# Weights requested one phase ahead in six places, and Y stores moved from ScalarE to SyncE in the RWKV scan

### What does this kernel compute?

```python
def wkv_scan(r, logw, k, v, a, b, s0):
    def step(s, inp):
        r_t, lw_t, k_t, v_t, a_t, b_t = inp
        sa = jnp.einsum('dbhij,dbhj->dbhi', s, a_t)
        s = s * jnp.exp(lw_t)[..., None, :] + sa[..., None] * b_t[..., None, :] + v_t[..., None] * k_t[..., None, :]
        return s, jnp.einsum('dbhij,dbhj->dbhi', s, r_t)
...
# the other phases that the change touches begin with a norm and then a product:
split_mixer_inputs(modulate(rmsnorm(x, g_mix[l]), sh1, sc1) @ w_in[l])       # mixer
jax.nn.sigmoid((hf @ router_w).astype(jnp.float32))                          # router
jnp.einsum('btd,ndr->nbtr', xw, w1)                                          # RWKV heads, low rank
p = h @ w_in                                                                 # latents (mla_project)
kv = (rmsnorm_2(kv_c, kv_norm_g) @ w_kvb)                                    # attention
d_x = (o * jax.nn.silu(g_x)) @ w_out                                         # last projection
```

### What does the change do?

`phase` takes semaphores that were made outside it. Six phases get their first weights from an `ahead` call in the norm phase, or other phase, that runs before them: the mixer (three of its ring), the router (its weights, bias and the shared expert), the RWKV heads (low-rank weights and the first pair of projections), the latents, the attention (first two pairs of `w_kvb`) and the last projection (its first half, issued when the last pair of heads is being transposed). Buffers are placed so that they are free at that time. In the scan SyncE issues the second half of a unit first, then its values, then Y stores, which were ScalarE's; the identities are preset from a narrow constant in wide copies; ScalarE clears one half of `RV`; the first unit's products alternate between two pairs of banks; and in the last chunk VectorE masks the next unit's products ahead of the state.

```diff
-def phase(nc, names):
+def phase(nc, names, before=None):
...
-        signals = by_name
+        signals = {**by_name, **(before or {})}
+        handles = list(signals.values())
...
+        if ahead:
+            @block.sync
+            def _(sp):
+                ahead(sp)
...
+def load_mixer(K, I, sp, W, n):
+    off, cols = MIXER_LOADS[n]
+    w = I["w_in"][0].rearrange("(k p) n -> p k n", p=P)
+    sp.dma_start(K.wring[:, n % RING, :, 0:cols], w[:, :, off:off + cols]).then_inc(W[f"w_in{n % RING}"], 16)
...
+                    norm_turn(K, range(NT), K.mods[:, 0, 0, :, :], K.mods[:, 0, 1, :, :], inv,
+                              ahead=lambda sp: [load_mixer(K, I, sp, W, n) for n in range(RING)])
...
+            norm_turn(K, range(JC, NT), K.mods[:, 1, 0, :, :], K.mods[:, 1, 1, :, :], K.inv,
+                      ahead=lambda sp: load_router(I, sp, R, rw, bias, Wb, shared))
...
+            norm_turn(K, range(NT), K.next_mods[:, 0, :, :], K.next_mods[:, 1, :, :], K.inv,
+                      ahead=lambda sp: load_heads(I, sp, H, E, wr, w2))
...
+                norm_turn(K, range(NT), K.mods[:, 0, 0, :, :], K.mods[:, 0, 1, :, :], K.inv,
+                          ahead=lambda sp: load_latents(I, sp, N, ws, gate_weights(pool_)))
...
+        # mla_latents
+        @block.sync
+        def _(sp):
+            for p in range(2):
+                load_values(K, I, sp, A, p)
...
+            # attention, SyncE, at its end
+            sp.wait_ge(S["turned"], 2 * NT * (PAIRS - 1))
+            load_out(I["mla_w_out_2"][0], sp, L, out_weights(pool_), 0)
...
+        # rwkv_scan
+        scb = lambda u, k: (SAB, SB) if u == 0 and k % 2 else (0, 1)
...
+            def values(u):
+                j = units[u][2]
+                if u < 2:
+                    sp.wait_ge(S[f"clr{u}"], 1)
+                else:
+                    sp.wait_ge(S["y_mm"], CH * (u - 1))
+                for ch in range(CH):
+                    v = rw[V_, j * P + ch * RC:j * P + (ch + 1) * RC, :].rearrange("t (h n) -> t h n", n=HD)
+                    for p in range(2):
+                        sp.dma_start(RV[vside[p], u % 2, ch, p::2, :], v[:, p::2, :]).then_inc(v_in[u % 2], 16)
+
+            def store(u, q):
+                d, j, b = units[u][1], units[u][2], (CH * u + q) // 2
+                sp.wait_ge(S["y_out"], b + 1)
+                for m in range(2):
+                    t0 = j * P + chunk(u, q - 1 + m) * RC
+                    for hg in range(2):
+                        at = (2 * m + hg) * RC
+                        sp.dma_start(Y[d, t0:t0 + RC, hg * 512:(hg + 1) * 512], yb[at:at + RC, b % 2, :])\
+                            .then_inc(y_st[b % 2], 16)
+
+            sp.dma_start(eye[:, :], I["consts"][:, EYE_COL:ALL_COLS]).then_inc(S["eye_in"], 16)
+            load(0, 0)
             sp.dma_start(mk[:, :, :], I["consts"][:, PAIR_COL:LANE_COL].rearrange("p (d n) -> p d n", d=2))\
                 .then_inc(S["masks_in"], 16)
             for u in range(N):
-                load(u, 0)
                 load(u, 1)
+                values(u)
+                if u >= 2:
+                    store(u - 2, CH - 1)
+                if u + 1 < N:
+                    load(u + 1, 0)
+                if u:
+                    store(u - 1, CH // 2 - 1)
...
                     if u == 0 and half:
-                        pool.wait_ge(S["preset"], 4)
-                        pool.memset(RV[:, 0, :, :, :], 0.0).then_inc(S["zeroed"], 1)
-                        pool.memset(RV[:, 1, :, :, :], 0.0).then_inc(S["zeroed"], 1)
+                        pool.memset(RV[:, 1, :, :, :], 0.0).then_inc(S["clr1"], 1)
...
-            for p, part in enumerate((E_, O_)):
-                ident = K.ident[part, part]
-                wide = ident.unsqueeze(1).broadcast_to([HD, CH, HD])
-                for k in range(CT):
-                    a = dve.tensor_copy(RI[part, k, :, RC:W], wide)
...
+            dve.wait_ge(S["eye_in"], 16)
+            dve.tensor_copy(every(RI[:, :, :, :])[:, :, RC:W], wide(slice(0, P))).then_inc(S["preset"], 1)
+            dve.tensor_copy(every(KI[E_, :, :, :])[:, :, 0:HD], wide(E_)).then_inc(S["preset"], 1)
+            dve.tensor_copy(every(KI[O_, :, :, :])[:, :, RC:W], wide(O_)).then_inc(S["preset"], 1)
...
-                    if u >= 0:
+                    if u >= 0 and q < CH - 1:
                         state(u, q)
                     if u + 1 < N:
                         scores(u + 1, 2 * q + 1)
+                    if u >= 0 and q == CH - 1:
+                        state(u, q)
...
                 act.activation(yb[:, b % 2, :], K.bank[YB][:, :], ACT.Copy).then_inc(S["y_out"], 1)
-                act.wait_ge(S["y_out"], b + 1)
-                for m in range(2):
-                    t0 = j * P + chunk(u, q - 1 + m) * RC
-                    for hg in range(2):
-                        at = (2 * m + hg) * RC
-                        act.dma_start(Y[d, t0:t0 + RC, hg * 512:(hg + 1) * 512], yb[at:at + RC, b % 2, :])\
-                            .then_inc(y_st[b % 2], 16)
...
+            act.wait_ge(S["eye_in"], 16)
+            left(0)
+            act.activation(RV[:, 0, :, :, :].rearrange("p c h n -> p (c h) n"),
+                           K.zeros[:, 0:HD].unsqueeze(1).broadcast_to([P, CH * H2, HD]), ACT.Copy).then_inc(S["clr0"], 1)
...
+                    if u < 0 and q == 1:
+                        left(1)
```

More of the change, by code:

```diff
@@ L106 @@
 FUTURE_COL = LANE_COL + RC * RC
[L107 removed]
+EYE_COL = FUTURE_COL + 2 * (P // RC) * (RC + 1)
+ALL_COLS = EYE_COL + 64
 def constants():
@@ L405, in _, with norm_turn @@
                         K.mods[:, 0, 1, :, :], K.mods[:, 0, 0, :, :], S["c_out"])
-def norm_turn(K, tiles, gain, shift, known=None):
+def norm_turn(K, tiles, gain, shift, known=None, ahead=None):
     nc = K.nc
@@ L415, in norm_turn @@
     with ExitStack() as c, phase(nc, names) as (block, S):
[L416 to L419, removed]
+        if known is None:
+            junk = c.enter_context(sbuf(nc, "norm_junk", [P, D], F32))
+            ssq, rms, inv = (c.enter_context(sbuf(nc, "norm_" + n, [P, NT], F32)) for n in ("ssq", "rms", "inv"))
         xn = c.enter_context(sbuf(nc, "norm_xn", [P, 2, D], F32))
@@ L488, with mixer_inputs @@
 UC, UX = TC + 2 * (TAPS // 2), TX + 2 * (TAPS // 2)
-def mixer_inputs(K, I, C, zT, cfa, cfs, ba):
+OFF_Z, OFF_BA = QKV, QKV + H1 * DK
+OFF_CF = OFF_BA + 16
+MIXER_LOADS = [(0, 512), (512, 512), (1024, 512), (OFF_Z, 512), (OFF_CF, 512), (OFF_CF + 512, 512), (OFF_BA, 16)]
+MIXER_SEMS = " ".join(f"w_in{i}" for i in range(RING))
+def load_mixer(K, I, sp, W, n):
+    off, cols = MIXER_LOADS[n]
+    w = I["w_in"][0].rearrange("(k p) n -> p k n", p=P)
+    sp.dma_start(K.wring[:, n % RING, :, 0:cols], w[:, :, off:off + cols]).then_inc(W[f"w_in{n % RING}"], 16)
+def mixer_inputs(K, I, C, zT, cfa, cfs, ba, W):
     nc = K.nc
[L496 to L500, removed]
+    loads = MIXER_LOADS
     names = ("pads mm_x mm_c qkv_out conv_x conv_c silu_done plain_out ba_turned ba_out "
-             + " ".join(f"w_in{i}" for i in range(RING)) + " tap_c tap_x")
+             + "tap_c tap_x")
     NU = 3
-    with ExitStack() as c, phase(nc, names) as (block, S):
+    with ExitStack() as c, phase(nc, names, W) as (block, S):
         w_in = (S["w_in0"], S["w_in1"], S["w_in2"])
@@ L512, in _ @@
         def _(sp):
[L513 to L517, removed]
+            for n in range(RING, len(loads)):
+                sp.wait_ge(S["mm_x"], 4 * (n - RING + 1))
+                load_mixer(K, I, sp, W, n)
         @block.tensor
@@ L1336, in _, with load_out, out_weights, output_projection @@
                         add_z(i + 1, d, high)
-def output_projection(K, srcT, w, gates, tiles, first_col, delta=None, final=None):
+def load_out(w, sp, L, wb, n):
+    sp.dma_start(wb[n], w.rearrange("(k p) n -> p k n", p=P)[:, :, n * 512:(n + 1) * 512]).then_inc(L[f"wo_in{n}"], 16)
+def out_weights(pool_):
+    return [pool_[:, n * 8 * TT:n * 8 * TT + KD * 512].rearrange("p (k n) -> p k n", k=KD) for n in range(2)]
+def output_projection(K, srcT, w, gates, tiles, first_col, L, wb, delta=None, final=None):
     nc = K.nc
-    with ExitStack() as c, phase(nc, "w_in0 w_in1 mm_done gated added sq_done v_step rms_done turned head_out g_in x_sq x_rms x_step normed stored") as (block, S):
-        wb = c.enter_context(sbuf(nc, "wo", [P, 2, KD, 512], F32))
+    with ExitStack() as c, phase(nc, "mm_done gated added sq_done v_step rms_done turned head_out g_in x_sq x_rms x_step normed stored", L) as (block, S):
         t = c.enter_context(sbuf(nc, "wo_gated", [P, 2, 512], F32))
-        w_in = (S["w_in0"], S["w_in1"])
+        w_in = (S["wo_in0"], S["wo_in1"])
         units = [(n, j) for n in range(2) for j in tiles]
@@ L1391, in _ @@
         def _(sp):
-            for n in range(2):
-                sp.dma_start(wb[:, n, :, :], w.rearrange("(k p) n -> p k n", p=P)[:, :, n * 512:(n + 1) * 512])\
```

(122 more changed lines are left out.)

103 lines of the change are left out of this document (47 added, 56 removed).

### What does the profiler show before the change?

The page is one execution under the profiler, slowest core; times in us unless marked ns, Lnnn a source line. Parts: engine busy times, 40 slices in busy tenths (PEclk is TensorE's granted clock), DMA queues, the critical chain, the costliest instruction groups (busy, mean ns, idle before and its releaser), DMA issues. The chain is left out here.

```text
span 3098.7 us, 48893 instructions
## 1 busy us (share of the span) xinstructions
PE 2552.3 (82%) x19595; PEld 1497.3 (48%) x19595; DVE 1365.3 (44%) x2735; ACT 705.4 (23%) x1346; POOL 483.7 (16%) x450
## 2 busy tenths in 40 slices
PE   5998855976599999993599999778887397989997
PEld 2553435935244443430255574367776144545553
DVE  1550556435111111114777869745554562034442
ACT  2110330111011111110344521122222013134430
POOL 0000132200311111110000000121210220025540
PEclk8999877996799999996799999899999798989999
DMA  5210510014499999977425653244342822021002
GB/s 187 100 55 8 211 21 18 5 54 151 150 401 364 417 410 392 399 316 290 146 73 144 165 155 147 76 122 116 111 117 57 343 109 90 6 37 19 14 1 88
DMA packets 329556, 471.36 MB, mean 152 GB/s; under 512 B 152079, under 2 KB 225731, under 8 KB 304629
## 3 DMA queue, kind: packets, MB, share of 16 engines
q1 hardware_dynamic: 297893, 367.53, 34.6%
q10 hardware_dynamic: 17568, 75.51, 6.1%
q0 software_dynamic: 13872, 25.21, 2.2%
HBM read 413.69 MB, written 76.60 MB: 158 GB/s over the span
## 5 line engine op out<-in xcount | busy, mean ns | idle before, releaser
L1840 PE MATMUL psum<-ex_w,hT 128*64 128x512 f32 (+1 forms) x1104 | 332.6, 623 | 24.5 <-DMA ex_w<-in_exp_w_up 22.7
L1840 PEld LDWEIGHTS psum<-ex_w,hT 128*64 128x64 f32 (+1 forms) x1104 | 125.7, 160 | 225.5 <-issue 223.3
L3858 POOL TENSOR_SCALAR at_p<-at_p,at_stats 128x768 f32<-128x768 f32 x64 | 140.2, 2203 | 268.6 <-DVE at_stats L3876 268.6
L537 PE MATMUL psum<-hT,weights 128*128 128x512 f32 x384 | 166.8, 592 | 0.0
L1856 PE MATMUL psum<-ex_w,slot_act_t 128*64 128x512 f32 (+1 forms) x552 | 163.4, 597 | 1.4 <-DVE slot_act_t L2076 1.4
L2076 DVE COPY slot_act_t<-psum 128x256 f32<-128x256 f32 x45 | 19.1, 424 | 326.5 <-PE psum L1848 326.5
L1825 POOL DMA_INDIRECT scratch_ys<-slot_out,slot_row x45 | 45.5, 1011 | 467.1 <-issue 404.4
L537 PEld LDWEIGHTS psum<-hT,weights 128*128 128x128 f32 x384 | 73.0, 190 | 86.7 <-issue 86.1
L3059 PE MATMUL psum<-rs_r_ident,rs_b 64*32 64x96 f32 x1536 | 87.4, 256 | 32.6 <-DVE rs_k_ident L3195 20.3
L2032 ACT ACTIVATE slot_silu<-psum 128x256 f32<-128x256 f32 x45 | 17.2, 383 | 399.2 <-PE psum L1840 399.2
L3756 PE MATMUL psum<-mla_kT,at_qT 128*128 128x512 f32 (+1 forms) x256 | 93.3, 489 | 2.6 <-DVE at_qT L3868 1.6
(11 more groups left out here) (559 smaller groups left out, 5075.4 us busy)
## 6 DMA issues: line engine op xcount, KB each, us to landing
ex_w<-in_exp_w_gate SPq DMA_DIRECT2D x64, 1024.0 KB, 9.7
ex_w<-in_exp_w_up SPq DMA_DIRECT2D x64, 1024.0 KB, 19.1
ex_w<-in_exp_w_down ACTq DMA_DIRECT2D x60, 1024.0 KB, 10.1
mod_ring<-in_w_mod SPq DMA_DIRECT2D x12, 2048.0 KB, 13.3
scratch_features<-tokens SPq DMA_DIRECT2D x96, 256.0 KB, 3.8
weights<-in_w_in SPq DMA_DIRECT2D x6, 2048.0 KB, 8.0
ex_w<-scratch_ys SPq DMA_DIRECT2D x8, 1536.0 KB, 15.1
ex_w<-in_mod_w SPq DMA_DIRECT2D x6, 2048.0 KB, 20.9
```

The source lines that it names most:

```text
L537: mm = pe.matmul(K.bank[2 * (f % 4)][:, :], K.wring[:, n % RING, k, m * P:(m + 1) * P], K.hT[:, k, TC:TT], start=(k == 0), stop=(k == KD - 1))
L1840: mm = pe.matmul(bank[at:at + n, :], XT[:, k, at:at + n], W[:, 0:2, k * DE:(k + 1) * DE], start=(k == 0), stop=(k == KD - 1))
L3858: pool.tensor_scalar(Pm[:, q % 2, u, :], Pm[:, q % 2, u, :], st[:, 3, u:u + 1], None, ALU.mult)\
```

### How long did it take before?

| | |
|---|---|
| measured | 3107.21 us, median of 3 (3106.02 to 3107.27) |
| profiled execution | 3100.58 us, span 3098.7 us |
| busy, share of the span | TensorE 82%, its weight loads 48%, VectorE 44%, ScalarE 23%, GpSimd 16% |
| scan | about 1991 to 2404 us; in 2068 to 2372 TensorE is busy 259 of 304 us, VectorE 167, ScalarE 85, GpSimd 58 |
| RWKV heads, 1525 to 1560 us | VectorE busy 33.9 of 35 us, TensorE 22.1 |
| TensorE waits for weights: router | 7.8 us |
| RWKV heads | 10.0 us |
| attention | 5.8 us |
| TensorE waits once in the scan's first unit for GpSimd's spread (`rs_k_ident`) | 10.2 us |

### Faster or slower?

New time over old: 0.9667, so faster.

The kernel after takes 3006.62 us (median of 4); measured with it the kernel before takes 3107.24 us, so the medians are 100.6 us apart, where 75 were predicted. One of the four executions was a slow one, 3565.84 us at a granted clock of 0.72; the other three took 2999.84 to 3010.85 us, and they alone make the ratio, 0.9667 with a 95% interval of 0.9643 to 0.9692, or 103 us less. The profiled execution took 3002.39 us, its span is 3000.7.

What follows compares the result with a forecast made beforehand. TensorE was taken to set the pace, its waits shrinking: 35 us from weights, 30 from the scan's Y stores and 10 from its start make 75 us off 3107, so 3032 us, range 3012 to 3054.

Steps and rivals of the forecast that it cites:

- the scan's two terms: RWKV scan: SyncE taking over ScalarE's Y stores was to save 30 us, and the scan's start 10 us together.
- The weights: Six phases' first weights, requested a phase earlier: TensorE's waits were to shrink by 35 us, the change of phase staying.
- The heads: RWKV heads' low-rank weights: 0 us of the 10.0 us wait, as their first 35 us are VectorE's (33.9 busy).
- about 0.6 us of rest on each wait: Scan, TensorE's waits for rs_w and rs_right (24.4 and 23.4 us): this rest stays for ScalarE's copy itself.
- The start: Scan's start: wide preset copies save about 3 us, the 10.2 us second-half wait mostly goes, less ScalarE's clears: 10 us together.
- The danger: SyncE's shared queue in the scan: stores hold loads, 10 us a unit, 120 us, about 3152 us; chance of slower 0.02.

### Why was the prediction wrong?

**Direction and the places were right, the sum was too small.** The forecast was 75 us less, a time of 3032 us; the kernel lost 100.6 us and takes 3006.6, below the range of 3012 to 3054. The step that failed is the size of the scan's two terms: 30 us for taking the stores of Y (the RWKV scan's output) from ScalarE and 10 us for the scan's start were forecast, and the traces show 44.0 and 16.4. That is 20.4 of the 25.6 us by which the sum was short. The other 5 us are not explained; the times from which the ratio comes, 2999.8 to 3010.9 us, themselves spread over 11 us. In what follows the scan's first slot goes from its first product to its first solve product, and its stretch from the first to the last solve product.

**The weights: right.** TensorE's six waits for the first weights of a phase were priced by what lay behind the change of phase, 35 us in all. In five of them only that change is left, 2.2 to 3.0 us each. With the six requests moved back into their own phases the kernel took 3043.1 us, 35 to 36.5 us more. The heads were priced at zero, as VectorE's work ahead of their products sets their first 35 us; their first low-rank product did start about 4 us sooner (17.1 us after the norm's first transposition instead of 21.0), and the last at the same 57 us as before.

**The main cause: ScalarE no longer issues the Y stores.** Four 64 KB stores cost ScalarE about 2 us to issue, twice in each of the scan's twelve units, and the next copy that TensorE needs waited behind them. With the stores alone put back on ScalarE the kernel took 3054.6 us; the stretch from the first to the last solve product took 359.4 us, against 316.2 in the kernel after and 360.2 in the one before. That is 43 of the 44 us. The converse holds too: on the kernel before, the stores' move with SyncE's new order of loads, and nothing else, brought the stretch to 317.9 us; with the stores' move alone it was 336.0.

**Why 44 and not 30.** First, the prediction left about 0.6 us of rest on each wait; 0.6 us on its 27 waits leaves 31.6 of the 47.8 us, which it counted as 30. The rest was smaller: the waits for `rs_w` kept 0.5 us each (5.7 us for 12), and most of those for `rs_right` went altogether (22.1 us for 14 became 4.1 us for 3). That took 36.7 us out of the two waits. Second, the clock was left out. Before, TensorE stood idle in each unit behind ScalarE and the granted clock was 0.95 to 1.00 from unit to unit and 0.85 in the last 23.5 us, 0.97 over the stretch, so some of it passed at the lower level, 1.2 GHz; after, it is 1.00, all at 2.4 GHz, and the same products take 7.5 us less busy time (302.5 to 295.0). With the stores back on ScalarE the clock was 0.94 and the busy time 309.3. The Trainium skill, "TensorE: Matmul & The Clock Gate", section "What's actually happening", says that the clock is set by how busy the engine has been recently and has these two levels. The traces agree in that the clock was 0.97 and 0.94 over the stretch with ScalarE's waits in it and 1.00 without them. The two parts add up: TensorE's idle time in the stretch fell by 36.5 us and its busy time by 7.5.

**The start.** The first slot was to lose most of the 10.2 us that TensorE waited for the second half of the first unit's features, 7 us in all. It lost 12.6 (31.8 to 19.2): the whole wait, and 2.5 us of busy time as the clock rose from 0.71 to 0.86. The first product came 3.8 us sooner after the scan's first instruction (8.65 us instead of 12.44), where 3 were forecast; that part came with the new presets and clears, as with only the stores' move and the new order of loads it was still 12.2. The new order of SyncE's loads is most of the slot's gain: with it and the stores' move, on the kernel before, the slot took 20.9 us; with the stores' move alone it stayed at 31.8; with the values ahead of the second half in the kernel after it took 25.5.

**The danger was real but small.** The prediction's way to a slower kernel was that stores on SyncE hold up the next loads: it counted some 28 issues of 0.45 us per unit and priced the harm at 120 us. The count was low. A unit has 32 issues, and over eleven units of the kernel after they take about 0.7 us each, some 22.6 us of each 27 us on SyncE, instead of 12.6; yet TensorE has no wait in the stretch for GpSimd's spread of the loads or for the inverses. With only the stores moved, and set ahead of a unit's second half, TensorE waited 14.3 us over the whole stretch for that half, and the kernel took 3082.5 us. That is 26 us under the one before, where the new order of loads with the stores' move gave 60; of the 34 us between them 18 lie in the stretch and 11 in the first slot. A second theory, that the values have to go behind the second half, fell for the steady stretch: with the values first, but the stores behind, it took 317.6 us. What fits all of them is the time from the start of a unit's values to its second half's first load: 5.2 to 6.3 us was hidden, 7.5 to 9.6 us was not. The stores ahead of the second half, without the values there, were not tried.

### What carries over to other kernels?

Look at the engine behind which the tensor engine waits for what it does just before: an "issue" gap in a copy engine's row, next to DMA issues of its own, is time that another engine's queue can take, and a wait that recurs in every unit is paid in every unit. When issues move to a queue that also loads, put them behind the load that is needed next; here the whole new order of SyncE's loads and stores was worth 34 us of 60. Price a removed wait at its whole length less the rest that the same kind of wait keeps elsewhere in the trace, and add what the granted clock gives back.

### What did the runs show of the hardware?

Issuing is not free for the engine that issues: a DMA of 64 KB took ScalarE 0.44 us to issue (median of 96; four in 1.7 to 2.8 us) and landed 2.6 us later, and its next copy stood still while it issued four. The Trainium skill, "DMA: Bandwidth & Descriptors", section "Issuing engines are not separate DMA queues", says that issuing from several engines saves only the sequencer's time, "usually small relative to the DMA itself". This trace agrees on the size, 0.44 us against 2.6, and the stores landed no later from SyncE (2.0 us); but here the sequencer's time was what counted, as TensorE waited behind it: 44 us of the kernel.

Short waits can cost more than their length: two idle gaps of about 2 us in each unit of 30 us went with a granted clock of 0.97 and 0.94 over the stretch in the two kernels that had them, and without them it was 0.98 to 1.00 in the six others. The price isn't fixed. In the kernel before, five of the first eleven parts of the stretch had a clock of 1.00 with the same gaps in them; with the stores put back on ScalarE ten of eleven had 0.94 or less.
